# Loading three row tiles in two column halves, on two DMA queues

### What does this kernel compute?

```python
def trunk(x, ...):
    h = rms_norm(x, norm_mix_g)
    x = x + pool_mixer(h, pool_w, pool_scale)        # windowed means over tokens, then a 256x256 matmul per group
    a = relu(rms_norm(x, norm_mlp_g) @ w_up)         # 1024 -> 4096
    x = x + (a * a) @ w_down                         # 4096 -> 1024
    return rms_norm(x, final_norm_g)
```

### What was edited?

The load of a row tile is cut at column 512. SP's queue issues the low half where it issued the whole tile. ACT issues the high halves of all three tiles ahead of its other work. Each half has a semaphore: DVE waits for the low one, ACT for the high one, and TensorE for both, ahead of its wait for the scaled band.

```diff
-        x_in = [sem(f"x_in{i}") for i in range(TILES)]
+        x_lo_in = [sem(f"x_lo_in{i}") for i in range(TILES)]
+        x_hi_in = [sem(f"x_hi_in{i}") for i in range(TILES)]
...
             def load_rows(i):
-                sp.dma_start(x_rows[:, i, 0:D], x_tiles[i]).then_inc(x_in[i], 16)
+                sp.dma_start(x_rows[:, i, 0:HALF], x_tiles[i, :, 0:HALF]).then_inc(x_lo_in[i], 16)
...
             def square_rows(i):
-                act.wait_ge(x_in[i], 16)
+                act.wait_ge(x_hi_in[i], 16)
...
+            for i in range(TILES):
+                act.dma_start(x_rows[:, i, HALF:D], x_tiles[i, :, HALF:D]).then_inc(x_hi_in[i], 16)
             act.wait_ge(const_set, CONSTS)
             nc.scalar.activation(warm[:, :], ones[:, 0:1], ACT.Square)
...
             def square_rows(i):
-                dve.wait_ge(x_in[i], 16)
+                dve.wait_ge(x_lo_in[i], 16)
...
             for i in range(TILES):
+                pe.wait_ge(x_lo_in[i], 16)
+                pe.wait_ge(x_hi_in[i], 16)
                 pe.wait_ge(half_scaled_dve, i + 1)
```

### Where does the old version spend its time?

One profiled execution on the slowest core, in us unless ns is written; L12 is line 12 of the kernel. 1 busy time (PEld: TensorE's weight loads), 2 busy tenths in 40 slices (PEclk: granted clock), 3 DMA queues, 4 the chain that ended last, 5 costly groups with the idle time before them and its releaser, 6 DMA issues.

```text
span 275.9 us, 4060 instructions; the slowest of 8 cores (274.0 to 275.9 us)
## 1 busy us (share of the span) xinstructions
PE 267.6 (97%) x1666; PEld 263.5 (96%) x1666; DVE 134.6 (49%) x201; ACT 124.5 (45%) x202; POOL 4.6 (2%) x15
## 2 busy tenths in 40 slices
PE   8799999999999999999999999999999999999992
PEld 8778999999999999999999999999999999999992
DVE  5389645327667864455445532344343434343214
ACT  3457574534766665556555534133343434343110
POOL 2100000000000000000000000000000000000002
PEclk9888888888888888888888888889999999999996
DMA  7997773442344244433443344334444444400005
GB/s 173 289 319 268 207 220 120 143 152 99 131 154 147 97 139 152 150 101 131 153 150 99 135 154 141 105 137 152 152 154 152 152 156 152 151 3 0 2 0 190
DMA packets 11970, 39.20 MB, mean 142 GB/s; under 512 B 1456, under 2 KB 1712, under 8 KB 11952
## 3 DMA queue, kind: packets, MB, share of 16 engines
q1 hardware_dynamic: 11664, 38.43, 42.9%
q10 hardware_dynamic: 288, 0.52, 0.5%
HBM read 37.63 MB, written 1.31 MB: 141 GB/s over the span
## 4 chain that ended last, share of the span: by engine, by line
PE 94%; DMA 2%; DVE 1%; issue 1%; ACT 0%; SPq 0%; DVEq 0%; POOL 0%
PE ps L620 29%; PE ps L619 29%; PE ps L618 29%; PE ps L631 3%; DMA x_rows<-x_tiles 2%; PE ps L647 2%; DVE result L570 0%; ACT junk L315 0%; PE ps L682 0%; DVEq L82 0%; PE ps L675 0%; POOL rs_x L578 0%; PE ps L680 0%; SPq L278 0%; PE ps L689 0%
## 5 line engine op out<-in xcount | busy, mean ns | idle before, releaser
L413 DVE TENSOR_TENSOR w_lo<-w_raw,w_hi 128x1024 fp32r<-128x1024 f32 x64 | 78.1, 1225 | 114.2 <-ACT w_hi L309 114.2
L309 ACT CAST w_hi<-w_raw 128x1024 fp32r<-128x1024 f32 x64 | 67.0, 1048 | 108.1 <-PE ps L620 108.1
L618 PE MATMUL ps<-h_hi,w_hi 128*128 128x320 f32 x256 | 86.3, 337 | 0.0
L619 PE MATMUL ps<-h_lo,w_hi 128*128 128x320 f32 x256 | 85.7, 335 | 0.0
L620 PE MATMUL ps<-h_hi,w_lo 128*128 128x320 f32 x256 | 85.7, 335 | 0.0
L618 PE MATMUL ps<-a_hi,w_hi 128*128 128x320 f32 x256 | 80.7, 315 | 0.0
L619 PE MATMUL ps<-a_lo,w_hi 128*128 128x320 f32 x256 | 80.7, 315 | 0.0
L620 PE MATMUL ps<-a_hi,w_lo 128*128 128x320 f32 x256 | 80.7, 315 | 0.0
L618 PEld LDWEIGHTS ps<-h_hi,w_hi 128*128 128x128 f32 x256 | 55.9, 219 | 0.2
L619 PEld LDWEIGHTS ps<-h_lo,w_hi 128*128 128x128 f32 x256 | 55.9, 219 | 0.2
L620 PEld LDWEIGHTS ps<-h_hi,w_lo 128*128 128x128 f32 x256 | 55.9, 218 | 0.0
(11 more groups left out here) (65 smaller groups left out, 95.5 us busy)
## 6 DMA issues: line engine op xcount, KB each, us to landing
w_raw<-weights SPq DMA_DIRECT2D x64, 512.0 KB, 3.3
x_rows<-x_tiles SPq DMA_DIRECT2D x3, 512.0 KB, 6.6
xt<-x_turned SPq DMA_DIRECT2D x4, 320.0 KB, 10.3
pw_raw<-pool_w SPq DMA_DIRECT2D x4, 256.0 KB, 8.9
out<-result SPq DMA_DIRECT2D x3, 256.0 KB, 2.4
out<-result ACTq DMA_DIRECT2D x2, 256.0 KB, 2.3
edges<-edge_bands SPq DMA_DIRECT2D x1, 64.0 KB, 3.3
ident<-ident_in SPq DMA_DIRECT2D x1, 64.0 KB, 14.3
```

Source lines behind the costliest of these rows:

```text
L309: nc.scalar.copy(w_hi[:, u % SPLIT, :, :], w_raw[:, u % RAW, :, :]).then_inc(w_hi_done, 1)
L413: nc.vector.tensor_tensor(w_lo[:, u % SPLIT, :, :], w_raw[:, u % RAW, :, :], w_hi[:, u % SPLIT, :, :].bitcast(f32), ALU.subtract).then_inc ...
L618: nc.tensor.matmul(dst, hi, b_hi, start=(opens and j == 0), stop=False)
L619: nc.tensor.matmul(dst, hi, b_lo, start=False, stop=False)
```

### What were the times without the change?

| | us |
|---|---|
| time, median of 3 runs | 278.25 (277.73 to 278.35) |
| time of the profiled execution | 277.66 |
| its span on the slowest core | 275.9 |
| TensorE busy | 267.6 (97%) |
| VectorE (DVE) busy | 134.6 (49%) |
| ScalarE (ACT) busy | 124.5 (45%) |
| SP's DMA queue (q1), share of 16 engines | 42.9% |
| ACT's DMA queue (q10), share of 16 engines | 0.5% |
| row tiles: median from issue to landing | 6.6 |

### What was predicted before the run?

The prediction took TensorE to bound the kernel, waiting on the load of tile 1. Likeliest was 0.6 us from the landing and 0.3 us from the clock, 278.25 - 0.9, about 277.4 us, range 276.3 to 278.5.

### Faster or slower?

The kernel now needs 0.92% more time.

The kernel became slower: 280.28 us median of 10 runs (279.54 to 281.08) beside 277.83 us for the kernel before (277.0 to 278.48), a ratio of 1.0092, 95% interval 1.0072 to 1.0111. The profiled execution took 280.32 us, with a span of 278.5 us on its slowest core (core 7), 2.6 us more than the 275.9 us of before (core 2).

A forecast was written before the change was run, and what follows sets the result against it.

The forecast's parts named there:

- the change counts only by when tile 1 lands and by what the wait does to TensorE's clock: TensorE's wait before tile 1's band matmuls: 0.6 us gained from the landing and 0.3 us from the clock.
- a second queue fills a part of the DMA engines' idle time before 4.30 us: Row tile loads: with ACT issuing high halves beside SP, tile 1 lands 0.5 to 0.8 us sooner.
- its outcome for the other side: Tile loads: queued high halves take bandwidth from tile 1's low half, complete about 1 us later; 279.3 us, slower 0.14.
- the clock was to give back 0.3 us: Band matmuls of tiles 1 and 2: a shorter wait spares 0.3 us of the 1.4 us the clock's fall costs.
- the three issues on ACT and the added waits of TensorE cost nothing: Early load stage: no cost from the added issues and waits, as ACT idles for 2 us there.
- The rival: Tile loads, from the experiments' theory: rows of a half, 2 KB not 4 KB, move slower; no chance given.

### Why was the prediction wrong?

The main cause of the measured loss: ACT's queue moved tile 2's high half while tile 1's low half, which TensorE's next work hangs on, was still waiting on SP's queue. When tile 1 had landed, at 9.20 us on average and not at 7.89, the cores had moved 1.81 MB where the kernel before had moved 1.53, at nearly the same rate (254 and 263 GB/s); tile 2's high half is 0.26 MB of the 0.28 MB more. With tile 2 alone put back on SP's queue, whole, 1.54 MB had moved when tile 1 had landed, at 8.53 us, and the time was 277.35 us beside 277.03 for the kernel before, where the change took 280.28 beside 277.83.

- Right: that the change counts only by when tile 1 lands and by what the wait does to TensorE's clock. Both terms make up the loss. On the slowest core tile 1's matmuls started at 11.87 us instead of 10.40, and those of tiles 1 and 2 took 6.82 us instead of 5.50; these 2.79 us cover the 2.6 us by which the span grew.
- Wrong, and the step that failed: that a second queue fills a part of the DMA engines' idle time before 4.30 us, so that tile 1 lands 0.5 to 0.8 us sooner. It landed 1.31 us later on average. The idle time was read from a DMA share of 0.63 between 0.70 and 4.30 us. But on the slowest core of the kernel before the first packet moves at about 1.75 us, ten slices of 0.175 us in which the engines are at zero; that is 1.05 of the 3.6 us, and over the rest 0.63 of 3.6 us is a share of 0.89. A second queue had nearly nothing to fill: 194 GB/s in place of 184 in that stage, and on average over the cores 0.62 MB had moved by 4.30 us after the change and 0.63 MB before. The average was taken over a stretch whose idle part lay before any data could move.
- Missed beside it: that a second queue changes the order of the bytes even where it doesn't change their number. The prediction named this way, high halves taking bandwidth from tile 1's low half, only as its outcome for the other side. It put it at about 1 us (279.3 us, with 0.14 for any slowdown), and it was what happened, with 2.45 us. Here the one queue held the loads in the order of need, and the second one moved what was needed last beside what was needed first. The Trainium skill states, in DMA: Bandwidth & Descriptors, under Queues, rings and completion order, that each DMA engine goes round the queues that have work for it, packet by packet. The trace agrees in part: from 5 to 8 us on the slowest core SP's queue moved 0.30 MB and ACT's 0.27 MB. But from 4 to 5 us, where SP's queue was at the edges (rows of 512 B) and then at tile 1's low half, it did worse than half:

```profile
q10 hardware_dynamic: 82, 0.16, 96.5%
q1 hardware_dynamic: 28, 0.01, 4.8%
```

  Those are the two queues of the slowest core after, packets, MB and share, from 4 to 5 us. By the profile's count 28 packets beside 82 are not equal turns, so the small rows alone don't explain it, and the cause stays open.
- Wrong in sign: the clock was to give back 0.3 us. It took 1.32 us more on the slowest core (a granted clock of 0.53 over the 6.82 us). After the change the matmuls of tiles 1 and 2 took 5.31 to 6.82 us on the three cores where TensorE had waited 2.6 to 3.4 us ahead of them, and 4.06 us on the five that had waited 1.4 us or less. With six matmuls whose results nothing reads put into that wait, they took 4.06 us on seven cores, and 5.41 us on the one where 2.44 us of wait were left.
- That the three issues on ACT and the added waits of TensorE cost nothing was right for the issues: they were over at 2.11 us, and on the slowest core the high half of tile 1 was there before ACT needed it. It was wrong by a little for the waits: from the start of DVE's scaling to tile 1's first matmul it is 0.48 or 0.49 us on every core after, 0.39 us before.
- The rival, that rows of 2 KB move slower, carries the smaller part at most. Up to tile 1's landing the rate was 254 GB/s beside 263. Whole tiles in rows of 4 KB with tile 2 on ACT's queue were later still (tile 1 landed at 10.07 us, 2.11 MB moved, 263 GB/s), and with tile 2 whole on SP's queue only 0.3 us of the landing stayed lost while tiles 0 and 1 kept their rows of 2 KB. That rest goes with a lower rate (235 GB/s beside 256), whose cause stays open.

### What carries over to other kernels?

Where one queue holds loads in the order in which they are needed, and the DMA engines are busy from the first packet on, a second queue has little bandwidth to give and can break the order: keep off it what is needed later. Parts of what is needed next did no visible harm there, but were no gain either (277.35 us beside 277.03). The Trainium skill states, in DMA: Bandwidth & Descriptors, under Issuing engines are not separate DMA queues, that issuing from more engines saves only the time of the issue. Here 1.26 MB beside 1.25 MB by 7 us bears it out. Read a DMA share only from the first packet on, and ask of each byte that a new queue moves early which byte it moves ahead of.

### What was not expected of the hardware?

- A late request on the second queue took long: 256 KB that ACT issued at 4.3 to 6.6 us, beside SP's queue with all its loads waiting, were there at 13.5 to 15.4 us on the eight cores. On the core where it was issued at 6.15 us, ACT's queue moved nothing from 8 to 10 us and 0.21 MB from 12 to 14 us, so it began late; why stays open.
- Six halves on one queue moved 0.92 MB by 7 us where three whole tiles moved 1.25 and six halves on two queues 1.26. Whether the order of issue or the rows of 2 KB do it stays open.
- Waits of TensorE of about 2 us were followed by the lower clock or not. In the kernel before, waits of 1.81 and 2.06 us were followed by matmuls of 5.50 and 5.44 us on cores 2 and 5, one of 1.97 us on core 6 by matmuls of 4.08 us. With tile 2 whole on SP's queue, one of 1.90 us was followed by 5.45 us, and after one of 2.31 us tile 1's 16 instructions still took 2.01 us at a granted clock of 1.00. So the length of the wait alone doesn't decide it. Where the clock fell, the delay cost its own length and 1.4 us more (5.50 less 4.09 us), or 2.8 us on the slowest core after the change (6.82 less 4.06 us).
